# Down weights of the mixture of experts in transfers of 2 MB with 16 KB per partition

## What was changed

The four rows of 512 x 2048 down weights per expert that used to be split as four steps of 128 rows are, in quads 0 to 6, split in two halves of 256 rows. Partition p gets rows 2p and 2p+1 of a half, which lie together in memory (16 KB), and a half comes as one transfer of 2 MB into two neighbouring slots of a ring row. So PE contracts over rows 2p+j, and the transposes of the activations take every second column. The first halves go to row 2 (experts 0 and 1) and row 0 (experts 2 and 3), the second halves to row 1 and row 2. The waits for used pieces follow from that, and halves and blocks get semaphores of their own. The last quad keeps its column blocks.

```diff
+    down_pair_v = w_down[0].rearrange("g e (k p j) d -> p (g e) k (j d)", p=P, j=2)
...
+        def pair_slots(d, e):
+
+            row = ((2, 0), (1, 2))[d][e // 2]
+            return piece_slot[row][:, 2 * (e % 2):2 * (e % 2) + 2, :]
...
-                        sp.dma_start(slot, down_v[:, ex, s - 8, :].rearrange("p a d -> p (a d)")
-                                     ).then_inc(piece_landed[s % ROWS][e], 16)
-
-            def load_quad(m, quad, blocks=False):
-
-                for s in range(STEPS):
...
+            def load_pair(quad, d, e):
+
+                sp.dma_start(pair_slots(d, e).rearrange("p s d -> p (s d)"),
+                             down_pair_v[:, one(quad * QE + e), d, :].rearrange("p a n -> p (a n)")
+                             ).then_inc(pair_landed[d][e], 16)
+
+            def load_steps(m, quad, first):
+
+                for s in range(first, 8):
+                    for e in range(EXTRA if first == ROWS and s == ROWS else 0, QE):
+                        used = QE * (s - ROWS) + e + 1
+                        if s < ROWS:
+                            used = (QE * 9 + 3 + e // 2, QE * 11 + 1 + e // 2, QE * 11 + 3 + e // 2)[s] - PIECES
+                        sp.wait_ge(piece_used, m * PIECES + used)
+                        load_piece(quad, s, e)
+
+            def load_down(m, quad):
+
+                for d in range(2):
                     for e in range(QE):
-                        sp.wait_ge(piece_used, m * PIECES + (QE * (s - ROWS) + e + 1))
-                        load_piece(quad, s, e, blocks)
+                        used = (QE * 5 + 2, QE * 5 + 4, QE * 6 + 2, QE * 6 + 4) if d == 0 else (
+                            QE * 7 + 2, QE * 7 + 4, QE * 9 + 1, QE * 9 + 2)
+                        sp.wait_ge(piece_used, m * PIECES + used[e])
+                        load_pair(quad, d, e)
...
             with sp.Fori(1, NQ - 1) as quad:
-                load_quad(quad, quad)
-            load_quad(NQ - 1, NQ - 1, blocks=True)
+                load_steps(quad, quad, 0)
+                load_down(quad, quad)
+            load_steps(NQ - 1, NQ - 1, 0)
+            load_blocks(NQ - 1, NQ - 1)
...
-            def act_transposed(m):
+            def act_transposed(m, paired=True):
...
                 for f in range(4):
-                    mm = nc.tensor.transpose(bank[7][:, f * P:(f + 1) * P], act_o[:, f * P:(f + 1) * P], ident[:, :])
+                    src = act_o[:, f * P:(f + 1) * P]
+                    if paired:
+                        src = act_o[:, f // 2 * 2 * P:(f // 2 + 1) * 2 * P].rearrange("p (q j) -> p j q", j=2)[:, f % 2, :]
+                    mm = nc.tensor.transpose(bank[7][:, f * P:(f + 1) * P], src, ident[:, :])
                 mm.then_inc(e_tr, 1)
...
                 for k in range(4):
-                    s = 8 + k
                     for q in range(4):
                         for e in range(QE):
-                            if q == 0:
-                                wait_piece(m, s, e)
+                            if k % 2 == 0 and q == 0:
+                                pe.wait_ge(pair_landed[k // 2][e], m * 16 + 16)
                             o = k * P + e * CAP
                             mm = nc.tensor.matmul(bank[q][e * CAP:(e + 1) * CAP, :], actT[:, o:o + CAP],
-                                                  piece_slot[s % ROWS][:, e, q * 512:(q + 1) * 512],
+                                                  pair_slots(k // 2, e)[:, k % 2, q * 512:(q + 1) * 512],
                                                   start=(k == 0), stop=(k == 3))
                             if q == 3:
                                 mm.then_inc(piece_used, 1)
```

More of the change, by code:

```diff
@@ L230, in decoder_block @@
         piece_landed = [[sem(f"piece_landed{r}_{e}") for e in range(QE)] for r in range(ROWS)]
+        pair_landed = [[sem(f"pair_landed{d}_{e}") for e in range(QE)] for d in range(2)]
+        block_landed = [[sem(f"block_landed{q}_{e}") for e in range(QE)] for q in range(4)]
         extra_landed = [sem(f"extra_landed{e}") for e in range(EXTRA)]
@@ L446, in _, with load_piece @@
                     ada_beside(K_OUT // 2 + 8 * u + i)
-            def load_piece(quad, s, e, blocks=False):
+            def load_piece(quad, s, e):
                 ex = one(quad * QE + e)
[L451 to L454, removed]
-                                 ).then_inc(piece_landed[s % ROWS][e], 16)
[L456 to L462, removed]
-                        sp.dma_start(slot, down_v[:, ex, s - 8, :].rearrange("p a d -> p (a d)")
-                                     ).then_inc(piece_landed[s % ROWS][e], 16)
@@ L466, in load_quad @@
-            def load_quad(m, quad, blocks=False):
-                for s in range(STEPS):
-                    for e in range(QE):
-                        sp.wait_ge(piece_used, m * PIECES + (QE * (s - ROWS) + e + 1))
-                        load_piece(quad, s, e, blocks)
+                sp.dma_start(piece_slot[s % ROWS][:, e, :].rearrange("p (j f) -> p j f", j=4),
+                             (gate_v if s < 4 else up_v)[:, ex, s % 4, :, :].rearrange("p a j f -> p (a j) f")
+                             ).then_inc(piece_landed[s % ROWS][e], 16)
@@ new lines, in load_block @@
+            def load_block(quad, q, e):
+                sp.dma_start(piece_slot[(8 + q) % ROWS][:, e, :].rearrange("p (k d) -> p k d", k=4),
+                             down_v[:, one(quad * QE + e), :, q * 512:(q + 1) * 512].rearrange("p a k d -> p (a k) d")
+                             ).then_inc(block_landed[q][e], 16)
+            def load_pair(quad, d, e):
+                sp.dma_start(pair_slots(d, e).rearrange("p s d -> p (s d)"),
+                             down_pair_v[:, one(quad * QE + e), d, :].rearrange("p a n -> p (a n)")
+                             ).then_inc(pair_landed[d][e], 16)
@@ L473, in _, with load_blocks @@
+            def load_blocks(m, quad):
+                for q in range(4):
+                    for e in range(QE):
+                        sp.wait_ge(piece_used, m * PIECES + (QE * (5 + q) + e + 1))
+                        load_block(quad, q, e)
             sp.wait_ge(t_bank, 8)
@@ L497, in _ @@
                              ).then_inc(extra_landed[e], 16)
[L498 to L501, removed]
+            load_steps(0, 0, ROWS)
+            load_down(0, 0)
             with sp.Fori(1, NQ - 1) as quad:
-                load_quad(quad, quad)
-            load_quad(NQ - 1, NQ - 1, blocks=True)
+                load_steps(quad, quad, 0)
+                load_down(quad, quad)
+            load_steps(NQ - 1, NQ - 1, 0)
+            load_blocks(NQ - 1, NQ - 1)
             sp.wait_ge(route_ok, 1)
@@ L509, in _ @@
                     with sp.Fori(0, NQ - 1) as quad:
-                        load_quad(ps * NQ + quad, quad)
-                    load_quad(ps * NQ + (NQ - 1), NQ - 1, blocks=True)
+                        load_steps(ps * NQ + quad, quad, 0)
+                        load_down(ps * NQ + quad, quad)
+                    load_steps(ps * NQ + (NQ - 1), NQ - 1, 0)
+                    load_blocks(ps * NQ + (NQ - 1), NQ - 1)
                 sp.wait_ge(sc_out, CREDIT + 8 * NQ * NPASS)
@@ L1001, in wait_piece @@
             def wait_piece(m, s, e):
-                pe.wait_ge(piece_landed[s % ROWS][e], m * (16 * STEPS // ROWS) + 16 * (s // ROWS + 1))
+                pe.wait_ge(piece_landed[s % ROWS][e], m * (16 * (3, 3, 2)[s % ROWS]) + 16 * (s // ROWS + 1))
             def columns_in(m, i, s0, b, extra=False):
@@ L1076, in down_block @@
                         if k == 0:
-                            wait_piece(m, s, e)
+                            pe.wait_ge(block_landed[q][e], m * 2 + 2)
                         o = k * P + e * CAP
@@ L1097, in last_down @@
                 pe.wait_ge(e_act, m + 1)
+                for d in range(2):
+                    for e in range(QE):
+                        pe.sem_inc(pair_landed[d][e], 16)
                 for q in range(4):
@@ L1118, in group @@
                     pe.wait_ge(g_raw, m * 4 + 12)
-                act_transposed(m + 1)
+                act_transposed(m + 1, following)
                 if following:
```

## The program it belongs to

```python
def hier_moe(h, w_group, b_group, w_expert, b_expert, w_gate_up, w_up, w_down):
    # hf: (256, 2048); gate and up: 2048 x 512 per expert; down: 512 x 2048 per expert
    ...
    for g in range(N_GROUPS):                                     # 4 groups of 8 experts
        a = jnp.einsum('nd,edf->nef', hf, w_gate_up[g])
        u = jnp.einsum('nd,edf->nef', hf, w_up[g])
        act = jax.nn.silu(a) * u * comb[:, g, :, None]
        out = out + jnp.einsum('nef,efd->nd', act, w_down[g])
```

## Where the time went without the edit

| | |
|---|---|
| time, median of 3 | 1663.95 us (1662.79 to 1664.96) |
| profiled execution, its own time | 1660.46 us |
| profiled execution, span | 1658.7 us |
| PE busy | 1350.8 us (81%) |
| VectorE busy | 669.7 us (40%) |
| ScalarE busy | 366.9 us (22%) |
| DMA over the whole span | 609.41 MB, mean 367 GB/s |
| DMA from 740 us to the end | 384.02 MB, mean 418 GB/s |

### Profiler output for the unedited kernel

The page is one execution under the profiler, slowest core; times in us unless marked ns, Lnnn a source line. Parts: engine busy times, 40 slices in busy tenths (PEclk is TensorE's granted clock), DMA queues, the critical chain, the costliest instruction groups (busy, mean ns, idle before and its releaser), DMA issues.

```text
span 1658.7 us, 18160 instructions
## 1 busy us (share of the span) xinstructions
PE 1350.8 (81%) x7027; PEld 734.8 (44%) x7027; DVE 669.7 (40%) x979; ACT 366.9 (22%) x661; POOL 36.0 (2%) x73
## 2 busy tenths in 40 slices
PE   4989999999999999886777677678677678686777
PEld 1558898888887777732112122122122122122111
DVE  2436899999898999630010010010010011011101
ACT  2224455456564344311001001001001001001000
POOL 2001003000000000000000000000000000000000
PEclk9999999999999999989898998998998888899889
DMA  9997997566679889979999999999999999999998
GB/s 351 398 380 260 362 352 245 197 226 225 219 259 346 326 323 326 394 313 426 425 424 425 424 424 421 425 425 424 425 424 417 426 425 419 426 424 425 424 413 307
DMA packets 134979, 609.41 MB, mean 367 GB/s; under 512 B 18664, under 2 KB 18664, under 8 KB 87276
## 3 DMA queue, kind: packets, MB, share of 16 engines
q1 hardware_dynamic: 126280, 603.66, 91.5%
q10 hardware_dynamic: 8616, 4.58, 0.9%
HBM read 606.08 MB, written 2.10 MB: 367 GB/s over the span
## 4 chain that ended last, share of the span: by engine, by line
PE 44%; DMA 39%; DVE 8%; issue 4%; ACT 3%; SPq 2%; ACTq 0%; DVEq 0%
DMA arena<-in_w_gate_up 19%; DMA arena<-in_w_up 10%; PE bank L1019 9%; DMA arena<-in_w_ada 8%; PE bank L628 5%; PE bank L630 5%; PE bank L629 5%; PE bank L1050 4%; PE bank L967 3%; PE bank L1068 3%; DVE arena L1517 3%; DVE w_lo L1505 2%; DMA arena<-in_w_down 2%; SPq L453 2%; PE bank L680 1%
## 5 line engine op out<-in xcount | busy, mean ns | idle before, releaser
L1019 PE MATMUL bank<-arena 128*32 128x512 f32 x2048 | 388.1, 701 | 177.5 <-DMA arena<-in_w_gate_up 100.5
L1019 PEld LDWEIGHTS bank<-arena 128*32 128x32 f32 x2048 | 85.1, 124 | 470.8 <-DMA arena<-in_w_gate_up 175.9
L628 PE MATMUL bank<-w_hi,hT_hi 128*128 128x512 f32 (+2 forms) x768 | 284.3, 370 | 11.0 <-DVE arena L1859 4.7
L630 PE MATMUL bank<-w_lo,hT_hi 128*128 128x512 f32 (+2 forms) x768 | 275.5, 359 | 0.0
L629 PE MATMUL bank<-w_hi,hT_lo 128*128 128x512 f32 (+2 forms) x768 | 275.2, 358 | 0.0
L1161 ACT ACTIVATE w_hi<-arena 128x1024 fp32r<-128x1024 f32 (+2 forms) x192 | 180.2, 947 | 216.8 <-PE bank L630 207.9
L1505 DVE TENSOR_TENSOR w_lo<-arena,w_hi 128x1024 fp32r<-128x1024 f32 (+2 forms) x192 | 206.4, 1081 | 18.9 <-ACT w_hi L1161 17.8
L1050 PE MATMUL bank<-arena 128*32 128x512 f32 x896 | 148.0, 698 | 42.4 <-DMA arena<-in_w_down 36.3
L1517 DVE SCALAR_TENSOR_TENSOR arena<-arena,cond 128x1024 f32<-128x1024 f32 x128 | 163.6, 1278 | 12.5 <-DMA arena<-in_w_ada 12.5
L628 PEld LDWEIGHTS bank<-w_hi,hT_hi 128*128 128x128 f32 x768 | 144.5, 188 | 36.5 <-DVE w_lo L1505 16.2
L630 PEld LDWEIGHTS bank<-w_lo,hT_hi 128*128 128x128 f32 x768 | 144.3, 188 | 12.8
(11 more groups left out here) (217 smaller groups left out, 970.8 us busy)
## 6 DMA issues: line engine op xcount, KB each, us to landing
arena<-in_w_gate_up SPq DMA_DIRECT2D x128, 1024.0 KB, 20.1
arena<-in_w_up SPq DMA_DIRECT2D x128, 1024.0 KB, 21.0
arena<-in_w_down SPq DMA_DIRECT2D x128, 1024.0 KB, 19.4
arena<-in_w_ada SPq DMA_DIRECT2D x128, 512.0 KB, 5.9
arena<-in_w_in SPq DMA_DIRECT2D x48, 768.0 KB, 4.6
arena<-in_w_ada SPq DMA_DIRECT2D x32, 1024.0 KB, 9.8
arena<-in_w_in SPq DMA_DIRECT2D x24, 752.0 KB, 6.5
arena<-in_w_out SPq DMA_DIRECT2D x16, 1024.0 KB, 6.8
```

Of the source, the lines that this page charges most:

```text
L628: nc.tensor.matmul(out, hi, w_hi[:, s, cols_], start=start, stop=False)
L630: return nc.tensor.matmul(out, hi, w_lo[:, s, cols_], start=False, stop=stop)
L1019: mm = nc.tensor.matmul(bank[b][e * CAP:(e + 1) * CAP, :], hG[:, 4 * c_ + j, o:o + CAP], slot[:, j * FE:(j + 1) * FE], start=(c_ == 0 and ...
```

## A guess before measuring

From 740 us to the end the weight stream, about 425 GB/s, was taken as the bound. Larger packets (2.5 us) and fewer completions (0.3 us) were to save 3 us, with the queue never dry: 1661.0 us, range 1656 to 1668.

## Measured

Run time went up by 1.5%.

| | before | after |
|---|---|---|
| median | 1663.37 us (1660.55 to 1664.96, 4 runs) | 1687.2 us (1685.35 to 1691.26, 4 runs) |
| ratio | | 1.0154, 95% interval 1.0138 to 1.0171 |
| span of the profiled execution | 1658.7 us | 1683.6 us |

The changed kernel is slower by 1.5%, some 24 us, and outside the range that was given.

The account below looks back on a forecast made before the run.

Parts of the forecast that it names:

- the range that was given: Whole kernel: predicted time of 1656 to 1668 us around 1661.0 us.
- The engines should stay fed: DMA queue in the down stage: 5.8 us left for an issue to become traffic, so the queue never runs dry.
- 28 in 3.63 us: PE's down stage: timeline count read as 28 products in 3.63 us, scaled to about 4.1 us for two passes.
- the same margin: DMA queue before the next quad's second step: the 5.8 us left for an issue to become traffic return there.
- longer PE waits lie off that path: PE from 740 us to the end: its longer waits cannot move the end, which the weight stream sets.
- The rival that was written down: DMA queue: engines dry for 1 us, twice in each of seven quads, about 1675 us; chance of slower 0.14.
- The transposes with stride two: Activation transposes: stride two lies off the path of the weight stream and cannot move the end; no time was given.
- The 3 us of the larger packets: Weight stream, quads 0 to 6: 16 KB packets save 2.5 us, fewer completions 0.3 us, in sum 3 us less.

## Looking back

### Why the prediction was wrong

**The main cause.** The kernel is bound by its weight stream, and the change lets the DMA engines run dry twice in each of seven quads, because a slot of a down half comes free only after two PE passes over all four experts, and PE starts on a half only when all of it has landed. Between 740 and 1600 us the stream fell from 424 to 411 GB/s, worth 27 us, and the time rose from 1663.37 to 1687.2 us. Only the waits were needed for most of it: the kernel before, with its own 1 MB transfers and 8 KB packets but these later loads and PE waits, took 1679.61 us (1.1% more). With the first halves again in pieces of 1 MB, each waiting for one slot, and PE taking the second halves two experts at a time, the loss was gone: 1.0003 of the time before (0.9993 to 1.0013).

**"The engines should stay fed": this step failed.** The prediction left 5.8 us between a release and an empty queue: 9.9 us of queued traffic less 4.1 us for two passes of 16 products. Both terms were mis-sized.

- The passes are longer, first by a wrong count. A product is two instructions: the down stage has 7 quads x 64 products, and the page before the change has x896 of them. The timeline's "28 in 3.63 us" are thus 14 products, and two passes of 16 are 64 instructions. At a granted clock of 1.00 these took 7.17 us (the kernel before with late loads). The second part is the clock: in the quad from 1159 to 1190 us of the changed kernel they took 8.84 us, and the granted clock was 0.50 (1.2 GHz) until about 1162.7 us. Over its seven quads the next load went out 8.7 to 10.6 us after PE's first product of the down stage; before the change, with one pass to wait for, it was 3.7 to 6.5 us. In the two quads with 10.6 us PE had also to wait, inside the passes, for the last transfer of the half, which landed 2.7 us after that first product.
- The queue was shorter. In that quad PE started at 1159.29 us, 0.2 us after the last of the four first transfers had landed, as the prediction had it, with two more transfers queued. But traffic broke off at about 1165.3 us, 6.0 us later and not 9.9. The sixteen engines don't keep step: they came to the end of their queued packets one after another between 1165.1 and 1168.4 us, and only some 2.9 MB of the 4.2 MB were still to move when PE started. 6.0 less 8.84 is -2.8 us where +5.8 was forecast.
- Traffic also needs time to come back. The loads were issued at 1168.0 and 1168.5 us, their first packets started at 1169.0 us, and from 1169 to 1171 us the windows have only 229 GB/s. The two transfers, 4.2 MB or 9.9 us at 425 GB/s, had landed 12.2 us after the second issue, 2.3 us more. The Trainium skill, "DMA: Bandwidth & Descriptors", section "Anatomy of one DMA — SWDGE (gpsimd) path", puts about 2 us of fixed cost on a transfer issued from GpSimd, most of it behind the last byte. For these transfers, issued by SyncE, the trace agrees with the size; but their first packets started 1 us after the first issue, so not all of it lay behind the last byte.

At the second moment, before the next quad's second step, the prediction saw the same margin. There PE started at 1180.77 us, traffic broke off at about 1189.5 us, 8.8 us later, and the next load went out at 1190.0 us, behind two passes of 9.1 us. In this case the passes alone used up the margin.

**That "longer PE waits lie off that path" failed with it.** PE's waits for a whole half set when slots come free, and so when loads are issued. The kernel before with late loads alone took 1.0052 of its time (1.0034 to 1.007); with PE also waiting for whole halves it took 1.011 (1.0089 to 1.0131).

The rival that was written down, dry moments twice in each of seven quads, was the right mechanism. It put 1 us on each, which gave 1675 us, and the chance of 0.14 on slower. In the quad from 1159 to 1190 us, the worst of the seven, the window from 1160 to 1170 us had 269 GB/s and lacks 3.7 us of a stream of 425; those from 1180 to 1200 us had 406 and 353 and lack 2.1 us. Over the whole stage 27 us in 14 places are 1.9 us each.

**What was right.** The stage is bound by the stream: every variant's time follows its GB/s between 740 and 1600 us (one profiled execution of each).

| kernel | GB/s, 740 to 1600 us | ratio to the kernel before |
|---|---|---|
| second halves alone as 2 MB | 425 | 1.0003 |
| kernel before | 424 | 1 |
| old transfers, late loads | 422 | 1.0052 |
| new transfers, PE two by two | 421 | 1.0053 |
| new transfers with 8 KB runs, PE two by two | 421 | 1.0071 |
| old transfers, late loads, PE waits for a half | 416 | 1.011 |
| new transfers with 8 KB runs | 411 | 1.0138 |
| the change | 411 | 1.0154 |

The transposes with stride two are no cause that can be told: with contiguous ones and 8 KB runs the ratio was 1.0138 (1.0121 to 1.0155), which overlaps that of the change (1.0138 to 1.0171).

**The 3 us of the larger packets** could not be told in the time, but the rate behind them was there. Over the 18 us that end 3 us after PE's first product of the down stage, a stretch full of down weights, the change and its form with PE two by two moved 428 to 431 GB/s in each of seven quads. The kernel before and the same two forms with 8 KB runs moved 424 to 427. That is a rise of about 1%, as forecast. With PE two by two the ratios were 1.0053 (1.0038 to 1.0067) with 16 KB and 1.0071 (1.0059 to 1.0083) with 8 KB, intervals that overlap.

**What stays open.** Late loads alone gave 0.5%, with PE's waits 1.1%, the change 1.5%. What the last 0.4% are was not isolated. A candidate, argued and not tried alone, is that a 2 MB load must wait for its second slot before its first megabyte is queued. It would need the late release to do harm: 28 transfers of 2 MB cost nothing that can be told where the release was early. How much of the loss is due to the low granted clock in the passes was not isolated either. With late loads alone the two quads with a granted clock of 1.00 through both passes kept 420 to 427 GB/s, and four of the other five dipped, down to 346 GB/s over 10 us.

### What to carry to other kernels

When a ring of buffers feeds a stream that binds, reckon from full ring to first release: the traffic still queued when the consumer arrives, less the time of all instructions up to the release (at the clock that is granted there), less the time in which an issue becomes traffic. Larger transfers that are freed in larger units lengthen the middle term, and here 1% more rate of the down weights was offered for 3% of the whole stream between 740 and 1600 us. Count instructions, not source products, when rows of a trace are scaled.

### What the runs showed of the hardware

- Products of different experts ran side by side, each in 32 columns of the array. At a granted clock of 1.00 a group of them started every 0.43 us, whether it held four experts (1163.1, 1163.5, 1164.0 us in the changed kernel) or two (1160.2, 1160.65, 1161.1 us with PE two by two), and within a group the starts lay within 0.02 us. So going from four to two nearly halves the rate of products. At a granted clock of 0.50 the groups started 0.85 us apart. The Trainium skill, "TensorEngine Tiling (Array Packing)", section "Key Properties", says that different tiles can do their weight loads and products in parallel; the trace agrees, as a group of four takes no longer than one of two.
- The sixteen DMA engines came to the end of one queued 2 MB transfer up to 3.4 us apart (1165.1 to 1168.4 us), so a queue starts to run short well before its last transfer lands.
- An empty DMA queue costs more than the time in which it is empty: after an issue at 1168.0 us the first packets started at 1169.0 us, and the full rate came back only at about 1171 us.
